# Tokens for compression stored once, the first position embeddings added in PSUM, the step to the second ones carried as an extra column

## The chip, the cores and the metric

The kernel runs on the 8 cores of one Trainium2 chip. Every core runs the same program on its own 128 of the 1024 tokens; nothing is exchanged between cores. The time of a run is the device time of the slowest core in microseconds (us), and the time of a kernel is the median of its runs. TensorE appears as PE (its weight loads as PEld), VectorE as DVE, ScalarE as ACT, GpSimd as POOL, and SyncE, which issues most DMAs, as SP.

## The reference

One decoder layer on x of 1 x 1024 x 1024 (float32): a projection, two attention mixers, gates, an output projection, a layer norm, and a squared-ReLU MLP. What matters here is the compression inside mixer A:

```python
idx = jnp.arange(n_c)[:, None] * 16 + jnp.arange(32)[None, :]      # n_c = 63 blocks of 32 tokens, every 16 tokens
k_cmp = compress_blocks(kc[:, idx], pos_k, w1k, w2k)               # the same for v
v_cmp = compress_blocks(vc[:, idx], pos_v, w1v, w2v)

def compress_blocks(blocks, pos, w1, w2):        # blocks (B, n_c, 32, G, 64), pos (32, 64), w1 (32, 64, 256)
    h = jax.nn.gelu(jnp.einsum('bclgd,ldf->bcgf', blocks + pos[:, None, :], w1))
    return jnp.einsum('bcgf,fd->bcgd', h, w2)
```

Block c takes tokens 16c to 16c+31, so its second 16 tokens are the first 16 of block c+1, but with another position embedding: token 16(c+1)+l is position l of block c+1 and position 16+l of block c.

## The kernel before

All eight cores hold the tokens rolled so that their own 128 come last. A float32 product is made of float32r halves: ACT copies an operand to its high part, DVE subtracts to get the low part, and `product` issues three matmuls (high by high, high by low, low by high). Weights come in units of up to 1 MB (`UNITS`), each split by ACT (`w_hi`, L725) and DVE (`w_lo`, L956) in two halves; raw and high parts lie in rings of slots, and the load of a unit (L619, on SP) waits for the unit that had its slot.

The order of the first third, on PE: eleven products on zeros (`stay_warm`, L1276); the projections kc and vc for all 1024 tokens, one 128-row part of x after another as it lands (L1299, units kv0 to kv3, accumulating into PSUM banks 0 to 3), with six more products on zeros behind each of the first two parts; the keys kb; the queries q0 to q3; the values from units v0 and v1, once for the turned first tokens and then in groups; the hidden layer of the compression from cmp_w1_0 to cmp_w1_3 (`hidden_piece`, 16 pieces); and then the attention with `project_kw`, `project_ks` and the gate pieces mixed in.

Between kc and vc and the hidden layer stand the blocks. `blocks(kind)` on DVE (L992) adds the positions to the tokens in PSUM and writes `cx_raw`, 128 partitions (parity of the position by 64 dimensions) x 16 tiles of positions x 128 blocks (2 groups by 64, the last of a group a zero); each of its four instructions for a kind writes 64 x 1008 elements. `blocks_high` (L754, ACT) and `blocks_low` (L998, DVE) split it, 128 x 2048 elements each. So each token is stored twice. In the program of DVE, `blocks(0)` stands between the splits of q3 and v0, `blocks(1)` and `blocks_low(0)` behind that of v1, and `blocks_low(1)` behind the first group of values.

From the pieces on, the order on each engine is the list `ORDER`, made when the program is built by `attention_order()`: for every step it has a cost (`work`), what it needs (`needs`) and the engine; it always places the ready step with the earliest start, where the steps in `eager` count as 0.1 to 0.3 later and ties go by the order of names in `engines`. The gelu is a chain through it: hidden_out (ACT L792) -> gelu_cube (three DVE steps, L1043 to L1047) -> gelu_tanh (ACT) -> gelu_end (DVE, last step L1053) -> gelu_turn (PE L1378) -> gelu_turned (ACT) -> compress (PE L1385, L1389) -> cmp_high (ACT) -> cmp_low (DVE L1057, L1059). The first turn of probabilities (turn 0, PE L1439) needs cmp_low, as they share PSUM banks.

## Time and profile before

| | us |
|---|---|
| median of 2 runs (lowest, highest) | 309.73 (309.03, 310.43) |
| the profiled execution, its own time | 309.21 |
| span of its slowest core (core 1), first to last instruction | 307.4 |
| spans of the other cores | 303.9 to 306.7 |
| PE busy on core 1 | 291.3 (95%) |
| PEld busy | 240.8 (78%) |
| DVE busy | 249.4 (81%) |
| ACT busy | 211.0 (69%) |
| POOL busy | 46.1 (15%) |
| chain that ended last: PE, DVE, DMA, ACT | 73%, 15%, 5%, 3% |
| of it DVE cx_raw L992, DVE cx_lo L998 | 3%, 1% |

The time of a run is 1.8 us above the longest span: that much lies around the instructions. A share of the chain is the time that the chain passes through a line; it is followed back from the last instruction through whatever released each step.

### The profile page before, as it was taken

Reading aid. Unit: us, or ns where it says so; the run is one execution under the profiler, and the core shown is the slowest. Engines: PE = TensorE matmul, PEld = TensorE weight load, DVE = VectorE, ACT = ScalarE, POOL = GpSimd, SP = SyncE. Lnnn points to the kernel's source line nnn. Section 1 sums busy time; section 2 is a strip of 40 time slices with the busy share of each in tenths; the row PEclk is TensorE's granted clock in tenths of the full one; section 3 lists DMA queues with packets and bytes.
Section 4 is the critical chain, followed back from the end, with each engine's and each line's share of the span. In section 5 each row is a group of like instructions: output and inputs, shape, how many; then the busy total and the mean of one; then the engine's idle time right before and its main releaser. Section 6 shows DMA issues by size and latency. Waiting matters only on the chain.

```text
span 307.4 us, 4306 instructions; the slowest of 8 cores (303.9 to 307.4 us)
## 1 busy us (share of the span) xinstructions
PE 291.3 (95%) x1556; PEld 240.8 (78%) x1556; DVE 249.4 (81%) x373; ACT 211.0 (69%) x329; POOL 46.1 (15%) x55
## 2 busy tenths in 40 slices
PE   8799995999999999999999999999999999999991
PEld 3488884999998887688878777657788888888880
DVE  2379679996986889999997992977989889889486
ACT  3376486465678598989799952617979779779430
POOL 4003000045011411883362000000000000000000
PEclk9999999999999999999999999999999999999997
DMA  6998699014894078303838999999999999995001
GB/s 161 311 344 254 255 299 328 4 68 168 243 272 141 0 248 300 140 2 136 280 130 255 308 334 329 355 343 346 346 337 302 317 345 345 332 329 210 0 0 68
DMA packets 14949, 71.37 MB, mean 232 GB/s; under 512 B 1424, under 2 KB 1696, under 8 KB 8528
## 3 DMA queue, kind: packets, MB, share of 16 engines
q1 hardware_dynamic: 14624, 70.36, 68.2%
q0 software_dynamic: 304, 0.74, 0.9%
q8 instruction: 12, 0.20, 0.2%
q14 instruction: 9, 0.07, 0.1%
HBM read 70.57 MB, written 0.52 MB: 231 GB/s over the span
## 4 chain that ended last, share of the span: by engine, by line
PE 73%; DVE 15%; DMA 5%; ACT 3%; issue 2%; POOL 1%; SPq 0%; DVEq 0%; ACTq 0%
PE ps L1251 46%; PE ps L1299 7%; PE ps L1586 4%; DVE w_lo L956 4%; PE ps L1452 4%; PE ps L1439 4%; DVE cx_raw L992 3%; DMA x_raw<-x_t 3%; PE ps L1424 2%; ACT w_hi L725 2%; DMA w_raw<-w_q 2%; DVE cx_lo L998 1%; PE ps L1617 1%; PE ps L1415 1%; DVE pt_lo L1098 1%
## 5 line engine op out<-in xcount | busy, mean ns | idle before, releaser
L956 DVE TENSOR_TENSOR w_lo<-w_raw,w_hi 128x1024 fp32r<-128x1024 f32 (+3 forms) x122 | 133.8, 1142 | 19.8 <-ACT w_hi L725 19.1
L725 ACT ACTIVATE w_hi<-w_raw 128x1024 fp32r<-128x1024 f32 (+3 forms) x122 | 113.0, 981 | 11.5 <-DMA w_raw<-w_q 7.2
L1251 PE MATMUL ps<-w_hi,turned_hi 128*128 128x512 f32 x64 | 25.9, 405 | 0.7 <-DVE turned_lo L1204 0.7
L1251 PE MATMUL ps<-w_hi,turned_lo 128*128 128x512 f32 x64 | 25.1, 392 | 0.0
L1251 PE MATMUL ps<-w_lo,turned_hi 128*128 128x512 f32 x64 | 25.0, 391 | 0.0
L1098 DVE TENSOR_TENSOR pt_lo<-ps,pt_hi 128x512 fp32r<-128x512 f32 (+1 forms) x32 | 21.2, 685 | 2.8 <-ACT pt_hi L825 2.6
L1251 PE MATMUL ps<-w_hi,u_hi 128*128 128x256 f32 (+1 forms) x96 | 21.7, 321 | 0.5 <-DVE u_lo L1222 0.5
L1251 PE MATMUL ps<-w_lo,u_hi 128*128 128x256 f32 (+1 forms) x96 | 21.5, 319 | 0.0
L1251 PE MATMUL ps<-w_hi,u_lo 128*128 128x256 f32 (+1 forms) x96 | 21.5, 318 | 0.0
L825 ACT ACTIVATE pt_hi<-ps 128x512 fp32r<-128x512 f32 (+1 forms) x32 | 18.1, 594 | 1.9 <-PE ps L1439 1.7
L1251 PE MATMUL ps<-w_hi,xh 128*128 128x256 f32 (+3 forms) x56 | 18.7, 335 | 0.2 <-DVE v_all L982 0.2
L1251 PEld LDWEIGHTS ps<-w_hi,u_hi 128*128 128x128 f32 x96 | 16.5, 188 | 2.8 <-DVE u_lo L1222 0.9
L1251 PE MATMUL ps<-w_hi,xl 128*128 128x256 f32 (+3 forms) x56 | 18.5, 330 | 0.0
L1251 PE MATMUL ps<-w_lo,xh 128*128 128x256 f32 (+3 forms) x56 | 18.5, 330 | 0.0
L1251 PE MATMUL ps<-xh,w_hi 128*128 128x320 f32 (+3 forms) x48 | 15.0, 340 | 3.1 <-DVE w_lo L956 3.1
L1007 DVE TENSOR_TENSOR xl<-x_raw,xh 128x1024 fp32r<-128x1024 f32 (+1 forms) x9 | 10.0, 1107 | 9.1 <-ACT xh L761 8.8
L1251 PEld LDWEIGHTS ps<-w_lo,u_hi 128*128 128x128 f32 x96 | 16.1, 189 | 1.4
L1251 PEld LDWEIGHTS ps<-w_hi,u_lo 128*128 128x128 f32 x96 | 16.1, 188 | 1.4
L702 POOL TENSOR_SCALAR p_wc<-p_wc,row_s,gate 128x640 f32<-128x640 f32 (+1 forms) x16 | 15.8, 1004 | 6.1 <-DVE row_s L1093 6.1
L761 ACT ACTIVATE xh<-x_raw 128x1024 fp32r<-128x1024 f32 (+1 forms) x9 | 8.7, 966 | 9.0 <-DMA x_raw<-x_t 9.0
L1251 PE MATMUL ps<-xh,w_lo 128*128 128x320 f32 (+3 forms) x48 | 14.8, 336 | 0.0
L1251 PE MATMUL ps<-xl,w_hi 128*128 128x320 f32 (+3 forms) x48 | 14.8, 336 | 0.0
(191 smaller groups left out, 651.6 us busy)
## 6 DMA issues: line engine op xcount, KB each, us to landing
w_raw<-w_up SPq DMA_DIRECT2D x16, 1024.0 KB, 17.5
w_raw<-w_down SPq DMA_DIRECT2D x16, 1024.0 KB, 19.0
w_raw<-w_gate SPq DMA_DIRECT2D x8, 1024.0 KB, 7.2
w_raw<-w_q SPq DMA_DIRECT2D x4, 1024.0 KB, 7.3
w_raw<-w_cmp_w SPq DMA_DIRECT2D x4, 1024.0 KB, 7.4
w_raw<-w_branch SPq DMA_DIRECT2D x4, 1024.0 KB, 6.3
w_raw<-w_out SPq DMA_DIRECT2D x4, 1024.0 KB, 14.1
x_raw<-x_t SPq DMA_DIRECT2D x7, 512.0 KB, 12.5
```

Source lines behind the costliest of these rows:

```text
L702: pool.tensor_scalar(row, row, row_s[:, c:c + 1], 1.0 if what == "swa" else gate[:, column:column + 1], ALU.mult, ALU.mult).then_inc(probs ...
L725: act.activation(hi_of(n)[:, tiles], unit(w_raw, RAW_SLOT, n)[:, tiles], ACT.Copy).then_inc(w_hi_ready, 1)
L825: act.activation(pt_hi[t % PT_RING][0:rows, :, :], ps[0:rows, T_BANKS[t % 2], :].rearrange("p (r q) -> p r q", r=R), ACT.Copy).then_inc(pt ...
L956: dve.tensor_tensor(lo_of(n)[:, tiles], unit(w_raw, RAW_SLOT, n)[:, tiles], hi_of(n)[:, tiles], ALU.subtract).then_inc(w_lo_ready, 1)
L992: dve.tensor_tensor(cx_raw[kind][rows, :, g * CB:(g + 1) * CB - 1], block_tokens(kind, g, parity), pos_t[rows, kind, :].unsqueeze(2).to_br ...
L1007: dve.tensor_tensor(xl[:, k, cols], x_raw[:, k, cols], xh[:, k, cols], ALU.subtract).then_inc(xl_ready, 1)
L1098: dve.tensor_tensor(pt_lo[t % PT_RING][0:rows, :, :], ps[0:rows, T_BANKS[t % 2], :].rearrange("p (r q) -> p r q", r=R), pt_hi[t % PT_RING] ...
L1251: done = pe.matmul(to, stat, moving[columns], start=first and n == 0, stop=last and n == 2)
L1299: done = pe.matmul(to, (hi_of if hi_w else lo_of)(n)[:, t, columns], (xh if hi_x else xl)[:, k, c], start=k == 0 and hi_w and hi_x, stop=k ...
L1439: done = pe.transpose(ps[0:rows, T_BANKS[t % 2], r * P:(r + 1) * P], probs(u)[:, r, at:at + rows], ident[:, :])
L1452: done = pe.matmul(ps[:, OUT_BANK, :], value_block(u, i)[0:rows], pt[t % PT_RING][0:rows, :, :].rearrange("p r q -> p (r q)"), start=first ...
L1586: done = pe.matmul(sum_part(i), turned[:, k, :], raw_of(n)[:, t, SUM_PARTS[i]], start=k == 0, stop=k == KT - 1)
```

## The change

Only 8 tiles of positions are stored, so each token once, with 64 blocks a group: `cx_hi` and `cx_lo` are now 128 x 8 x 129. The first 16 position embeddings are added to kc and vc in PSUM by PE: a float32 matmul with 16 contraction rows, 512 moving columns, for kc and for vc behind each of the first two parts of x, where the six products on zeros stood. ACT splits straight from PSUM (four 64 x 512 instructions a kind), DVE subtracts straight from PSUM (four more), and `cx_raw`, its adds and its zeroed edges go. For the second 16 positions, `hidden_piece` takes the same tokens one column further (columns 1 to 128), and column 128 holds the step between the two sets of embeddings; row 127 of the hidden layer then holds what the step gives. The units cmp_w1_0 and cmp_w1_2 now hold the second half of w1, and the other two the first half, with 127 stationary columns. After hidden_out, a new step `shared_add` on PE spreads row 127 over all rows (one float32 matmul, 512 columns), and DVE adds it to `g_in` ahead of the cube. The new steps are in the planner's tables. In the programs of ACT and DVE the splitting of the blocks moves ahead: kind 0 behind q1, kind 1 behind v0. A 16 KB DMA for the position rows is issued first on ACT, the identity is made on POOL ahead of its DMA issues, and four tiny instructions split the step.

```diff
-            "hidden_out": [0.48], "gelu_cube": [1.7], "gelu_tanh": [0.5], "gelu_end": [1.1], "gelu_turn": [0.43], "exp_table": [1.4], "sigmoid": [2.3, 0.95],
+            "hidden_out": [0.48], "shared_add": [0.86], "gelu_cube": [2.4], "gelu_tanh": [0.5], "gelu_end": [1.1], "gelu_turn": [0.43], "exp_table": [1.4], "sigmoid": [2.3, 0.95],
...
-    engines = {"pe": ("project_kw", "project_ks", "gelu_turn", "compress", "turn", "weigh", "scores", "piece", "branch_b", "branch_a"),
+    engines = {"pe": ("project_kw", "project_ks", "shared_add", "gelu_turn", "compress", "turn", "weigh", "scores", "piece", "branch_b", "branch_a"),
...
-                "hidden_out": lambda: {"piece": HIDDEN_PIECES}, "gelu_cube": lambda: {"hidden_out": 1},
+                "hidden_out": lambda: {"piece": HIDDEN_PIECES}, "shared_add": lambda: {"hidden_out": 1},
+                "gelu_cube": lambda: {"shared_add": 1},
...
-    cx_raw = [sb(f"cx_raw{i}", 131 + 8 * i, [P, CT, KV * CB]) for i in range(2)]
-    cx_lo = [sb(f"cx_lo{i}", 131 + 8 * i, [P, CT, KV * CB], F32R) for i in range(2)]
-    cx_hi = [sb(f"cx_hi{i}", 147 + 8 * i, [P, CT, KV * CB], F32R) for i in range(2)]
+    pos_rows = sb("pos_rows", 145, [CMP_STRIDE, 2, P])
+    pos_step = sb("pos_step", 146, [P, 2, CT // 2])
+    cx_lo = [sb(f"cx_lo{i}", 131 + 4.5 * i, [P, CT // 2, KV * CB + 1], F32R) for i in range(2)]
+    cx_hi = [sb(f"cx_hi{i}", 147 + 4.5 * i, [P, CT // 2, KV * CB + 1], F32R) for i in range(2)]
...
-                       ap=[list(rows.ap[0]), [2, CT], [CMP_STRIDE, CB - 1]])
+                       ap=[list(rows.ap[0]), [2, CT // 2], [CMP_STRIDE, CB]])
+    def block_columns(cx, kind, g, parity):
+        return cx[kind][parity * HEAD_DIM:(parity + 1) * HEAD_DIM, :, g * CB:(g + 1) * CB]
...
+        pool.memset(ident[:, :], 0.0).then_inc(ident_step, 1)
+        pool.wait_ge(ident_step, 1)
+        pool.affine_select(out=ident[:, :], in_=ident[:, :], pattern=[[-1, P]], compare_op=ALU.not_equal,
+                           fill=1.0, base=0, channel_multiplier=1).then_inc(ident_ready, 1)
         pool.dma_start(pos_t[:, :, :], cmp_pos).then_inc(pos_in, 16)
         pool.dma_start(w2[:, :, :], cmp_w2).then_inc(w2_in, 16)
         pool.dma_start(sink_row[:, :], sinks.partition_broadcast(P)).then_inc(sinks_in, 16)
         pool.dma_start(query[:, :], query_token).then_inc(query_in, 16)
-        pool.memset(ident[:, :], 0.0).then_inc(ident_step, 1)
-        pool.wait_ge(ident_step, 1)
-        pool.affine_select(out=ident[:, :], in_=ident[:, :], pattern=[[-1, P]], compare_op=ALU.not_equal,
-                           fill=1.0, base=0, channel_multiplier=1).then_inc(ident_ready, 1)
         pool.memset(eps[:, :], LN_EPS).then_inc(eps_ready, 1)
-        for kind in range(2):
-            blocks = cx_raw[kind][:, :, :].rearrange("p t (g c) -> p t g c", g=KV)
-            pool.memset(blocks[:, :, :, CB - 1:CB], 0.0).then_inc(edge_ready, 1)
...
-            act.wait_ge(cx_ready, 2 * KV * (kind + 1))
-            act.activation(cx_hi[kind][:, :, :], cx_raw[kind][:, :, :], ACT.Copy).then_inc(cx_hi_ready, 1)
+            act.wait_ge(unit_done, U["kb"])
+            for g in range(KV):
+                for parity in range(2):
+                    act.activation(block_columns(cx_hi, kind, g, parity), block_tokens(kind, g, parity),
+                                   ACT.Copy).then_inc(cx_hi_ready, 1)
+        act.dma_start(pos_rows[:, :, :], first_pos).then_inc(pos_rows_in, 16)
         for part, (k, cols) in enumerate(X_PARTS):
             if part == 0 or (k % 2 == 0 and k > 0):
                 split(U["kv0"] + k // 2)
             act.wait_ge(x_loaded[part], 16)
             act.activation(xh[:, k, cols], x_raw[:, k, cols], ACT.Copy).then_inc(xh_ready, 1)
-        for name in ("kb", "q0", "q1", "q2", "q3"):
+        act.wait_ge(pos_step_ready, 1)
+        for kind in range(2):
+            act.activation(cx_hi[kind][:, :, KV * CB], pos_step[:, kind, :], ACT.Copy).then_inc(pos_step_hi_ready, 1)
+        for name in ("kb", "q0", "q1"):
             split(U[name])
+        blocks_high(0)
+        split(U["q2"])
         act.wait_ge(unit_done, U["kb"] + 1)
         keys_high("swa", KB_BANK)
+        split(U["q3"])
         split(U["v0"])
+        blocks_high(1)
         act.wait_ge(unit_done, U["q1"] + 1)
         act.activation(q_rows[:, 0, :], ps[:, Q_BANK[0], :], ACT.Copy).then_inc(q_copied[0], 1)
         split(U["v1"])
         act.wait_ge(unit_done, U["q3"] + 1)
         act.activation(q_rows[:, 1, :], ps[:, Q_BANK[1], :], ACT.Copy).then_inc(q_copied[1], 1)
-        blocks_high(0)
         split(U["cmp_w1_0"])
...
-            if group == 1:
-                blocks_high(1)
...
-        def blocks(kind):
-            dve.wait_ge(pos_in, 16)
-            dve.wait_ge(edge_ready, kind + 1)
+        def blocks_low(kind):
+            dve.wait_ge(cx_hi_ready, 2 * KV * (kind + 1))
             for g in range(KV):
                 for parity in range(2):
-                    rows = slice(parity * HEAD_DIM, (parity + 1) * HEAD_DIM)
-                    dve.tensor_tensor(cx_raw[kind][rows, :, g * CB:(g + 1) * CB - 1], block_tokens(kind, g, parity),
-                                      pos_t[rows, kind, :].unsqueeze(2).to_broadcast([HEAD_DIM, CT, CB - 1]),
-                                      ALU.add).then_inc(cx_ready, 1)
-        def blocks_low(kind):
-            dve.wait_ge(cx_hi_ready, kind + 1)
-            dve.tensor_tensor(cx_lo[kind][:, :, :], cx_raw[kind][:, :, :], cx_hi[kind][:, :, :],
-                              ALU.subtract).then_inc(cx_lo_ready, 1)
+                    dve.tensor_tensor(block_columns(cx_lo, kind, g, parity), block_tokens(kind, g, parity),
+                                      block_columns(cx_hi, kind, g, parity), ALU.subtract).then_inc(cx_lo_ready, 1)
...
+        dve.wait_ge(pos_in, 16)
+        dve.tensor_tensor(pos_step[:, :, :], pos_t[:, :, CT // 2:CT], pos_t[:, :, 0:CT // 2],
+                          ALU.subtract).then_inc(pos_step_ready, 1)
         split(U["kb"])
+        for kind in range(2):
+            dve.wait_ge(pos_step_hi_ready, kind + 1)
+            dve.tensor_tensor(cx_lo[kind][:, :, KV * CB], pos_step[:, kind, :], cx_hi[kind][:, :, KV * CB],
+                              ALU.subtract).then_inc(pos_step_lo_ready, 1)
         dve.wait_ge(sinks_in, 16)
         dve.tensor_scalar(sink_neg[:, :], sink_row[:, :], -1.0, None, ALU.mult).then_inc(sink_neg_ready, 1)
         dve.wait_ge(query_in, 16)
         dve.tensor_scalar(seen[:, :], query[:, :], float(CMP_LEN - 1), None, ALU.is_ge).then_inc(seen_ready, 1)
-        for name in ("q0", "q1", "q2", "q3"):
+        for name in ("q0", "q1"):
             split(U[name])
-        dve.wait_ge(unit_done, U["kb"])
-        blocks(0)
+        blocks_low(0)
+        split(U["q2"])
+        keys_low("swa", KB_BANK)
+        split(U["q3"])
         split(U["v0"])
-        keys_low("swa", KB_BANK)
+        blocks_low(1)
         split(U["v1"])
-        blocks(1)
-        blocks_low(0)
         split(U["cmp_w1_0"])
         queries_low("swa")
...
-            dve.wait_ge(hidden_copied, 1)
+            dve.wait_ge(shared_added, 1)
+            dve.tensor_tensor(g_in[:, :], g_in[:, :], ps[:, SHARED_BANK, :], ALU.add).then_inc(gelu_step, 1)
+            dve.wait_ge(gelu_step, 1)
             dve.tensor_tensor(g_t[:, :], g_in[:, :], g_in[:, :], ALU.mult).then_inc(gelu_step, 1)
-            dve.wait_ge(gelu_step, 1)
+            dve.wait_ge(gelu_step, 2)
             dve.tensor_scalar(g_t[:, :], g_t[:, :], 0.044715, 1.0, ALU.mult, ALU.add).then_inc(gelu_step, 1)
-            dve.wait_ge(gelu_step, 2)
+            dve.wait_ge(gelu_step, 3)
...
-                stay_warm(6)
+                if part == 0:
+                    pe.wait_ge(ident_ready, 1)
+                    pe.wait_ge(pos_rows_in, 16)
+                for kind, bank in enumerate((KC_BANK, VC_BANK)):
+                    pe.matmul(ps[:, bank + part, :].rearrange("p (b l) -> p b l", l=CMP_STRIDE), pos_rows[:, kind, :],
+                              ident[0:CMP_STRIDE, 0:CMP_STRIDE].unsqueeze(1).to_broadcast(
+                                  [CMP_STRIDE, HALF // CMP_STRIDE, CMP_STRIDE]), start=False, stop=False)
...
-        pe.wait_ge(ident_ready, 1)
-        pe.wait_ge(cx_ready, 2 * KV)
+        pe.wait_ge(cx_lo_ready, 2 * KV)
...
+        def add_shared():
+            pe.wait_ge(hidden_copied, 1)
+            pe.matmul(ps[:, SHARED_BANK, :], ident[:, P - 1:P].to_broadcast([P, P]), g_in[:, :], start=True,
+                      stop=True).then_inc(shared_added, 1)
...
-            pe.wait_ge(cx_lo_ready, kind + 1)
+            pe.wait_ge(cx_lo_ready, 2 * KV * (kind + 1))
+            pe.wait_ge(pos_step_lo_ready, kind + 1)
+            first, rows = (1, P) if i % 2 == 0 else (0, P - 1)
             for tt in tiles:
                 weights_ready(n, tt)
-                t = (i % 2) * CT // 2 + tt
-                done = product([ps[:, HIDDEN_BANK, kind * CMP_HIDDEN:(kind + 1) * CMP_HIDDEN]], cx_hi[kind][:, t, :],
-                               cx_lo[kind][:, t, :], [hi_of(n)[:, tt, :]], [lo_of(n)[:, tt, :]], t == 0, t == CT - 1)
+                done = product([ps[0:rows, HIDDEN_BANK, kind * CMP_HIDDEN:(kind + 1) * CMP_HIDDEN]],
+                               cx_hi[kind][:, tt, first:first + rows], cx_lo[kind][:, tt, first:first + rows],
+                               [hi_of(n)[:, tt, :]], [lo_of(n)[:, tt, :]], i % 2 == 0 and tt == 0,
+                               i % 2 == 1 and tt == CT // 2 - 1)
...
-            found.append(tiles(w1[i // 2], (i % 2) * count * P, count, 0, cols))
+            found.append(tiles(w1[i // 2], (1 - i % 2) * count * P, count, 0, cols))
```

## Rows read from the trace of the kernel before

**Rows 1.** the waits of PE, core 1, 30 to 112 us

```profile
PE ps L1251 <- DVE w_lo L956: 3.1, 2, 1.8
PE ps L1251 <- DVE v_all L982: 0.2, 1, 0.2
```

**Rows 2.** PE in order of time, core 1: start us, us, what, [idle before <-releaser]

```profile
46.68 0.39 PE L1251 MATMUL ps<-w_hi,xl 128*128 128x512 f32 x1
...
52.50 0.45 PE L1251 MATMUL ps<-xh,w_hi 128*128 128x384 f32 x1 [1.34 <-DVE w_lo L956]
```

**Rows 3.** the chain that ended last, in order of time, core 1: start us, us, what

```profile
12.90 1.31 PE ps L1276 x6
...
33.32 6.01 DMA w_raw<-w_q
```

**Rows 4.** instructions of DVE by form, core 1, 0 to 112 us (xcount | busy us, mean ns)

```profile
L956 DVE TENSOR_TENSOR w_lo<-w_raw,w_hi 128x1024 fp32r<-128x1024 f32 x20 | 23.5, 1219 | 4.7 <-ACT w_hi L725 4.5
...
L992 DVE TENSOR_TENSOR cx_raw<-ps,pos_t 64x1008 f32<-64x1008 f32 x8 | 9.6, 1204 | 0.2
...
L998 DVE TENSOR_TENSOR cx_lo<-cx_raw,cx_hi 128x2048 fp32r<-128x2048 f32 x2 | 4.6, 2288 | 0.0
...
L964 DVE TENSOR_TENSOR k_slc<-ps,k_slc 64x512 fp32r<-64x512 f32 x6 | 4.1, 686 | 0.5 <-ACT k_slc L732 0.4
...
L956 DVE TENSOR_TENSOR w_lo<-w_raw,w_hi 128x816 fp32r<-128x816 f32 x4 | 3.9, 1004 | 0.1
...
L964 DVE TENSOR_TENSOR k_lo_swa<-ps,k_hi_swa 64x256 fp32r<-64x256 f32 x4 | 1.7, 422 | 0.1
```

**Rows 5.** the same of ACT, 14 to 112 us

```profile
L725 ACT ACTIVATE w_hi<-w_raw 128x1024 fp32r<-128x1024 f32 x21 | 20.9, 1052 | 7.2 <-DMA w_raw<-w_q 7.2
...
L732 ACT ACTIVATE k_slc<-ps 64x512 fp32r<-64x512 f32 x8 | 4.7, 593 | 3.4 <-PE ps L1251 3.2
```

**Rows 6.** the chain again, float32 products of 2 x 1024 columns

```profile
186.74 3.44 PE ps L1586 x12
```

**Rows 7.** span and granted clock of two cores

```profile
core 1: 307.4 us, clock 0.993
...
core 5: 306.7 us, clock 0.993
```

**Rows 8.** PE in order of time, core 5

```profile
48.15 0.41 PE L1251 MATMUL ps<-xh,w_hi 128*128 128x384 f32 x1 [1.10 <-DVE w_lo L956]
```

**Rows 9.** DVE, PE and ACT in order of time around the gelu, core 1

```profile
90.22 0.69 DVE L1053 TENSOR_TENSOR g_out<-g_u,g_in 128x512 f32<-128x512 f32 x1
...
92.89 0.60 PE L1378 MATMUL ps<-ident,g_out 128*128 128x128 f32 x4
```

**Rows 10.** the chain again, around the compressed keys, core 1

```profile
99.41 0.45 PE ps L1385 x4
99.85 1.02 PE ps L1389 x8
...
107.05 0.59 ACT k_slc L732
```

**Rows 11.** busy time of the engines in two stretches, core 1

```profile
core 1: us, PE busy (x) PEld busy (x) DVE busy (x) ACT busy (x) POOL busy (x), PEclk, DMA share, GB/s
0.00:10.00 10.00, 7.78 (x23) 3.44 (x23) 1.82 (x4) 2.63 (x4) 3.33 (x13) 1.00 0.71 185
120.00:150.00 30.00, 29.26 (x160) 24.02 (x159) 29.49 (x66) 27.00 (x54) 17.84 (x16) 1.00 0.35 124
```

**Rows 12.** PE in order of time, the start, core 1

```profile
1.18 4.88 PE L1276 MATMUL ps<-idle 128*128 128x512 bf16 x11 [1.18 <-DVE idle L1002]
...
11.06 0.47 PE L1299 MATMUL ps<-xh,w_hi 128*128 128x512 f32 x1 [2.11 <-ACT xh L761]
```

**Rows 13.** weight loads by form, core 1, whole span

```profile
L1251 PEld LDWEIGHTS ps<-w_hi,cx_hi 128*128 128x128 f32 x32 | 6.1, 192 | 0.3 <-issue 0.3
...
L1276 PEld LDWEIGHTS ps<-idle 128*128 128x128 bf16 x23 | 2.5, 120 | 5.1 <-issue 3.0 <-DVE idle L1002 1.2
```

25 lines of the change are left out of this document (15 added, 10 removed).

## The prediction

> **What bounds the kernel now.** The page by engine shows two busy ones, PE at 291.3 us and DVE at 249.4 us of a span of 307.4, and in the chain that ended last the two lines of the blocks on DVE (L992 and L998) hold 3% and 1%, some 12 us. Read alone, that promises several us. The waits of PE say how much of it PE can get back: from 30 to 112 us it waited 3.1 us in two pieces for DVE's `w_lo` and 0.2 us once for `v_all` [rows 1]. PE in order of time shows where: q3 is done at 46.9 (46.68 and some 0.23 for a product of 512 columns), the values begin 1.8 us late, and their second unit, v1, starts at 52.50 after another 1.34 [rows 2]. Between 53 and 107 us PE has work in front of it at nearly every moment; a DVE step on the chain there is late by a hair only. So the reader should see a DVE that is behind in one place, ahead of v0 and v1, and a PE that sets the pace on both sides of it. What the change does to the time is read from when v1 starts, and from what it adds to PE.
>
> **DVE and ACT, part by part.** Removed on DVE are eight adds at 1.204 and two subtractions at 2.288, 14.2 us [rows 4]. Added are eight subtractions of 64 x 512 from PSUM; the keys of the selected blocks have that form at 0.686, so 5.5 us [rows 4]. ACT's two large copies become eight of 64 x 512, at 0.593 each, 4.7 us [rows 5], about what goes. The four tiny instructions for the step stand where DVE and ACT wait for x and the q weights anyway, and kb, behind them, is needed 7 us later: nothing; without that cover under 1 us.
>
> Not the sum but the place counts, since half of the new work moves ahead of q2 and q3. The new chain starts when kv3 is done, for `blocks_high(0)` now waits for that. Kv3's end is 33.32, as the load of the last q unit starts there [rows 3]; with a shift of 0.4 (below) it is 33.7. ACT: 4 x 0.6 = 2.4, to 36.1. Then DVE without a gap: blocks_low(0) 4 x 0.69 = 2.75; q2 2 x 1.22 = 2.4; the swa keys 4 x 0.42 = 1.7; q3 2.4; v0 2 x 1.0 = 2.0; blocks_low(1) 2.75; the first half of v1 1.0 [rows 4]. That is 15.0, and with a handover v1 can start at 51.2 to 51.3, against 52.50 [rows 2]: **1.2 us gained**, not 3.1. Ahead of v1 there is even more block work than before, 5.5 us against 4.9 (one kind's adds); the gain is that half of it now falls into the 4.5 us that DVE idled for the high parts of weights [rows 4]. On the way q3's first half is ready at 36.1 + 2.75 + 2.4 + 1.7 + 1.2 = 44.2, and PE wants it a quarter of the q's time ahead of 46.9, at 44.2 plus the shift of 0.4: just in time. ACT ends its own list (blocks, q2 at 2 x 1.05, keys, q3, v0, blocks, v1 [rows 5]) some 2 us ahead of DVE. The wait of 0.2 at `v_all` goes too, as both `blocks_low` are done by then: 1.4 in all.
>
> **What is added on PE.** First, behind the second part of x, six bf16 products on zeros lie on the chain at 1.31 us [rows 3]; their place is taken by two float32 matmuls of 512 columns. Float32 work ran at 3.44 us for 2 x 1024 columns [rows 6], so 0.86 for 512, and 1.72 for two: 0.4 later. That 16 contraction rows instead of 128 make it cheaper has no row; bounds 0.4 x 2 (two) = 0.8 and 1.72 (no help from the few rows), taken at the latter, the nearest row. Behind the first part PE sat idle for 2.11 us anyway [rows 12], so the two there are free as long as the position rows land within some 11 us; they are 16 KB issued first on ACT. The shift of 0.4 is contained in the 51.2 above. Second, `shared_add` is one such matmul: **0.86 on PE**, in a stretch in which PE never rests. Its DVE add is 0.7 and lies in DVE's idle time behind 92 us. The hidden layer keeps its 96 products of 256 columns. On core 1: -1.4 + 0.86 = -0.5.
>
> **What the planner does with the longer gelu.** `shared_add` waits for hidden_out (0.48 and 0.2), while `project_kw` is ready 0.2 late by its eager term; by the table's costs the latter's key is earlier by 0.05, so it goes first, and PE comes to `shared_add` one block of 7 us later. At present the gelu is done at 90.9 and PE turns it at 92.89 [rows 9]: a slack of 2 us that this cannot live on. The cube then runs behind `project_kw`, the turn behind the first half of ks, and `compress` (0.45 + 1.02) behind the second half, which ends at 107.05 now [rows 10]. In us: 107.05 - 1.4 + 0.86 - 1.47 = 105.0 for the end of ks, 106.5 for compress, and after four small copies and subtractions (four of 64 x 256 would be 1.7 [rows 4]; they are smaller, I take 1.1) turn 0 at 107.6, 0.6 later than now. The last keys are split 2 us sooner in exchange, and gate pieces fill PE meanwhile. Bounds of this on the whole: 0 and +1.3; I take 0, as DVE, now idle just before 107, gets the keys' work early.
>
> **Other cores.** Core 5 is only 0.7 us behind core 1 [rows 7], and its wait at v0 was 1.10 [rows 8] where core 1's was 1.8; its gain at v1 is smaller by that, 0.6, and it would end where it did, at 306.7 to 306.9. Core 1 ends at 306.9. So the slowest core gains 0.5. Against the profiled execution's 309.21 that is 308.7; the median of the runs, 309.73, lies 0.5 above that execution, and **the forecast is 309.2**.
>
> **Two rules against two rows.** The new copies read PSUM in steps of 16 elements. DVE's adds do so already: from 512 to 1008 elements it took 0.518 us more, 1.04 ns an element, with the step in the longer form only [rows 4]; the step costs DVE nothing. For ACT no row has one. The Trainium skill (SBUF — State Buffer, "Door 1: The DMA port swizzle") says of PSUM that any pattern that is not contiguous slows an access down markedly, in its words for matmuls. The DVE row does not agree with a general form of it. If ACT paid double, 0.6 more for each of eight, the chain above would lose 2.4 ahead of kind 0 and start kind 1 late as well, v1 at 54.6, and the time would be 309.73 + 2.1 - 0.2 + 0.86 = 312.5: a rival.
>
> Half of the hidden products now load 127 stationary columns. A load of 128 float32r columns is in the trace at 192 ns, one of 128 bf16 columns at 120 ns [rows 13]. The Trainium skill (TensorE: Matmul & The Clock Gate, "Weight-path perf modes — Fast Weight Load (FWL) and DoubleRow") has the fast load only for exactly 128 columns that are not float32. The rows give the float32r load no such speed, so there should be nothing to lose; if there is, 48 loads become slower by about the difference, 72 ns, all of it on PE: 3.5 us, 312.7.
>
> **The rivals.**
> 1. *Forecast*, v1 starts 1.2 sooner, PE pays 0.86: 309.2 (its own range 308.3 to 310.2). Chance 0.63.
> 2. *Slower, by the compressed keys*: turn 0 waits for cmp_low, and from 120 to 150 us DVE is busy 29.49 of 30 [rows 11], so a late start of the attention is not made up. Turn 0 0.6 later and 0.6 of cmp_low pushed into the full stretch give +1.2: 310.9 to 311.0. It decides if the turns, not the gate pieces, are what PE lacks at 110 us. Against it: the keys are ready sooner. 0.16.
> 3. *The chain is right about DVE*: all of 3.3 comes back, less 0.86: 307.3. It needs the new block work to be half of what I have ahead of v1. 0.09.
> 4. *TensorE's clock*: the first eleven products of 512 columns took 4.88 us, 0.44 each, the pace of 1.2 GHz, though the granted clock reads 1.00 in that stretch [rows 11, 12], and six later ones 1.31, 0.22 each, that of 2.4 [rows 3]. If PE falls to the lower pace because two matmuls on 16 rows stand where six full ones did, the six products behind the gap cost 1.3 and the two float32 ones 1.7 more: 312.2. Against it: the busy time there is no shorter than before. 0.05.
> 5. *Strided copies on ACT*, 312.5: 0.03. *Slow 127-column loads*, 312.7: 0.04.
> That the change doesn't do what it says (the blocks still on the path because the wait for kv3 comes late) is part of 2 and 3.
>
> **How the numbers follow.** Cases 1 to 3 hold 0.88; the range runs from the edge of case 3 to just past case 2: 307.3 to 311.4. About 2% (6 us) is what a measurement of this kernel can tell from no change. None of the cases reaches it; slower by that needs two of the last three together, faster nothing that I can see. Chances: faster 0.01, within 0.96, slower 0.03.
>
> **What the changed profile would show.** The step is right if DVE's block subtractions take 0.69 and ACT's copies 0.60; if PE starts v1 with kv3's end + 17.5; if PE still waits for `w_lo` there, 1.5 to 2 us, and no longer at v0; if two float32 matmuls fill 1.7 us ahead of the third part of x; if `shared_add` runs directly behind `project_kw` and `compress` behind the second half of ks. It is wrong if PE waits for kb or q2, if products behind the first parts come 0.44 apart, if PEld rows of 127 columns are longer than 192 ns, or if PE waits anew between 107 and 120 us.

## The result: slower by 0.8%, and the profile after

| | before | after |
|---|---|---|
| median of all runs (lowest, highest) | 309.50 (307.81, 343.92), 33 runs | 311.44 (310.33, 330.39), 34 runs |
| ratio after to before, 95% interval | | 1.0082 [1.0060, 1.0105] |
| profiled execution, its own time | 309.21 | 311.46 |
| span of its slowest core | 307.4 | 309.6 |

Slower by 0.8%, some 2.5 us; the interval leaves 1 out. The forecast was 309.2 in a range of 307.3 to 311.4. In some executions part of the cores runs at a lower clock whatever the kernel, and on the chip of the first four experiments all executions did: ratios are taken from executions without this, such cores are left out of every reading, and the stretches of those four are read from cores 4 to 7, which it spares there between about 64 and 182 us.

DVE lost what it was to lose. The block work, by form over core 1's whole span (xcount | busy us, mean ns of one | idle before), answers to [rows 4, 5, 13]:

```profile
L1002 DVE TENSOR_TENSOR cx_lo<-ps,cx_hi 64x512 fp32r<-64x512 f32 x8 | 5.5, 689 | 3.1 <-ACT cx_hi L760 2.9
...
L760 ACT ACTIVATE cx_hi<-ps 64x512 fp32r<-64x512 f32 x8 | 4.8, 599 | 1.8 <-PE ps L1310 1.6
...
L1262 PEld LDWEIGHTS ps<-w_lo,cx_hi 128*128 128x128 f32 x16 | 3.0, 189 | 0.0
...
L1262 PEld LDWEIGHTS ps<-w_hi,cx_lo 128*127 128x127 f32 x16 | 3.0, 188 | 0.0
```

Eight subtractions of 0.689 us each where there were 14.2 us of adds and subtractions, eight copies of 0.599 us each, and loads of 127 columns as long as those of 128 (188 and 189 ns).

PE in order of time on core 1 shows where v0 and v1 begin, beside [rows 2] (start us, us, what, [idle before <-releaser]):

```profile
47.07 0.33 PE L1262 MATMUL ps<-xh,w_hi 128*128 128x384 f32 x1
...
51.34 0.44 PE L1262 MATMUL ps<-xh,w_hi 128*128 128x384 f32 x1 [2.02 <-DVE w_lo L968]
51.62 0.34 PE L1262 MATMUL ps<-xl,w_hi 128*128 128x384 f32 x1
51.79 0.34 PE L1262 MATMUL ps<-xh,w_lo 128*128 128x384 f32 x1
...
52.84 0.48 PE L1262 MATMUL ps<-xh,w_lo 128*128 128x384 f32 x1
53.12 0.52 PE L1262 MATMUL ps<-xh,w_hi 128*128 128x384 f32 x1
53.44 0.52 PE L1262 MATMUL ps<-xl,w_hi 128*128 128x384 f32 x1
```

v0 no longer waits, and v1 starts at 51.34 instead of 52.50, as forecast. Then comes something that the trace of before does not have: from 53.12 the same products stand 0.32 us apart instead of 0.17, the pace of 1.2 GHz for 384 columns and no longer that of 2.4. The stretches of two cores say the same (column order as in [rows 11]; the last but two is the granted clock). Core 1, then core 4, which waited 1.77 at the same place, and last core 1 of the kernel before:

```profile
50.00:60.00 10.00, 8.66 (x54) 8.67 (x55) 4.44 (x5) 3.75 (x9) 0.00 (x0) 0.83 0.42 156
60.00:70.00 10.00, 10.00 (x73) 10.00 (x72) 6.53 (x21) 5.31 (x18) 2.79 (x2) 1.00 0.27 52
```

```profile
50.00:60.00 10.00, 8.22 (x64) 8.15 (x64) 4.99 (x7) 4.23 (x12) 0.00 (x0) 1.00 0.41 149
```

```profile
50.00:60.00 10.00, 8.66 (x64) 8.34 (x63) 9.72 (x11) 3.63 (x10) 0.00 (x0) 1.00 0.37 134
```

On cores 0, 1, 3 and 5 the granted clock is 0.83 in this stretch, and from v1's start to the first hidden product it takes 22.14 to 22.17 us; on the other four the clock is 1.00 and it takes 20.64. So 1.5 us are lost on each core that it hits, and core 1's first hidden product stands at 73.48, where it was at 73.53 before.

The second loss is behind the hidden layer. The chain that ended last, in order of time, core 1 (start us, us, what):

```profile
92.91 0.87 PE ps L1392 x2
93.78 0.02 issue
93.80 0.70 DVE g_in L1052
...
96.40 0.73 DVE k_wc L976
...
98.87 0.83 DVE k_wc L976
...
99.73 0.44 DVE g_u L1062
...
100.93 0.66 PE ps L1400 x4
```

and PE there, where gelu's transpose, the compress product and turn 0 begin, and one wait that has grown:

```profile
92.74 1.02 PE L1392 MATMUL ps<-g_in,ident 128*128 128x512 f32 x2
...
100.93 0.66 PE L1400 MATMUL ps<-ident,g_out 128*128 128x128 f32 x4 [1.23 <-DVE g_out L1064]
...
107.74 0.60 PE L1407 MATMUL ps<-g_turned,w 128*128 128x128 f32 x4
...
111.26 0.92 PE L1461 MATMUL ps<-ident,p_swa 128*128 128x128 f32 x7
...
125.03 0.91 PE L1437 MATMUL ps<-k_wc,q_st_nsa 128*128 128x320 f32 x4 [1.13 <-DVE m_neg L1093]
```

Before gelu is finished, DVE makes the window keys' low parts, four of 0.73 to 0.83 (`kw_low`), and PE runs out of work: 1.23 us for `g_out`. The gelu's transpose comes at 100.93 against 92.89 before [rows 9], turn 0 at 111.26 against 106.85.

In the kernel before the last of these waits was in two pieces, 0.70 together (core 1):

```profile
124.91 1.80 PE L1415 MATMUL ps<-k_wc,q_st_nsa 128*128 128x320 f32 x8 [0.43 <-DVE m_neg L1082]
126.98 0.91 PE L1415 MATMUL ps<-k_wc,q_st_nsa 128*128 128x320 f32 x4 [0.27 <-DVE m_neg L1082]
```

To see both losses apart, two marks on PE are enough: the first hidden product (the first matmul on `cx_hi`) and the first transpose of `merged`, far behind, where all orders are alike again. Between them lie 111.1 to 111.2 us before and 113.2 to 113.3 after, on each of eight cores. **This stretch is 2.1 us longer on every core.** Below it is called the stretch between the marks; a third mark, kb's first product, stands for the end of kv3. The waits of PE in the stretch (those over 0.15 us, core 4) add up to 1.4 before and to 2.55 after.

### The profile page after: what moved, and what is told of

It is laid out like the page before. It is cut to its first block, busy times and chain, and to the rows that moved or that the text cites. A ratio compares the mean times of both kernels' runs of the same rounds, so it can differ in the third digit from the quotient of the medians.

```text
span 309.6 us, 4319 instructions; the slowest of 8 cores (307.5 to 309.6 us)
## 1 busy us (share of the span) xinstructions
PE 294.2 (95%) x1554; PEld 242.6 (78%) x1554; DVE 242.0 (78%) x375; ACT 212.9 (69%) x337; POOL 42.8 (14%) x53
## 4 chain that ended last, share of the span: by engine, by line
PE 76%; DVE 13%; DMA 4%; ACT 4%; issue 3%; DVEq 0%; SPq 0%; ACTq 0%
PE ps L1262 47%; PE ps L1310 7%; PE ps L1614 4%; PE ps L1474 4%; PE ps L1461 4%; DVE w_lo L968 3%; DMA w_raw<-w_v 2%; ACT w_hi L729 2%; PE ps L1446 2%; PE ps L1437 2%; DMA x_raw<-x_t 2%; PE ps L1645 1%; PE ps L1319 1%; DVE p_slc L1093 1%; DVE k_slc L976 1%
## 5 line engine op out<-in xcount | busy, mean ns | idle before, releaser
L1262 PEld LDWEIGHTS ps<-w_hi,turned_hi 128*128 128x128 f32 x64 | 12.0, 188 | 2.9 <-DVE turned_lo L1215 1.0
```

The costliest lines, as they stand in the source:

```text
L1262: done = pe.matmul(to, stat, moving[columns], start=first and n == 0, stop=last and n == 2)
```

## The experiments

**The step's addition taken out.** No `shared_add`, no add into `g_in`, the planner's costs as before.

```diff
-            dve.wait_ge(shared_added, 1)
-            dve.tensor_tensor(g_in[:, :], g_in[:, :], ps[:, SHARED_BANK, :], ALU.add).then_inc(gelu_step, 1)
-            dve.wait_ge(gelu_step, 1)
+            dve.wait_ge(hidden_copied, 1)
```

> The changed kernel without shared_add: no matmul that spreads row 127, no add to g_in, and the planner's tables for the gelu as before, so the order behind the hidden layer is that of the kernel before. It leaves out of the compressed tokens the part of the second positions that the step column carries. Between the first hidden product and the end of the span the kernel before took 233.8 to 233.9 us on every core and the changed one 235.9 to 236.5. Theory A (the longer gelu is the loss: 0.87 of PE for the matmul and 1.23 of PE's wait for g_out): 233.9 +- 0.2, and the time falls by about 2.1 us against the changed kernel, to a ratio of 1.001 +- 0.002 against the kernel before. Theory B (the stored-once layout costs in the hidden layer itself, by 127-column loads or by shifted reads): this stretch stays above 235.5.

Measured: 111.0 to 111.1 us between the marks, the 111.1 to 111.2 of the kernel before. The time is 322.52 (8 runs) beside 322.38 (11 runs) of the kernel before on that chip. The expectations of the first four speak of the stretch up to the end of the span; it can't be read here (236.2 us on core 5), as the granted clock of cores 4 to 7 is 0.81 for some 15 us or more behind 182 us.

**Only the longer gelu, in the kernel before.** The blocks with positions stay; `shared_add`, the add on DVE and their costs in the planner come in.

> The kernel before with only the longer gelu: shared_add on PE and the add on DVE, with the planner's tables of the change, everything ahead as before. (Row 127 comes from an all-zero block here, so it adds zeros.) Theory A: from the first hidden product to the end 236.0 +- 0.3 in place of 233.8, ratio against the kernel before 1.007. If the loss needs the rest of the change too (theory B), this stretch stays below 234.5 and the ratio below 1.003.

Measured: 113.41 to 113.48 between the marks (time 324.58, 11 runs, 2.2 above the kernel before), and the same wait on core 5:

```profile
92.09 1.02 PE L1380 MATMUL ps<-g_in,ident 128*128 128x512 f32 x2
...
100.28 0.66 PE L1388 MATMUL ps<-ident,g_out 128*128 128x128 f32 x4 [1.23 <-DVE g_out L1057]
```

These two settle it from both sides: the longer gelu alone (product, add and table entries), without anything of the new blocks, is the whole loss behind the hidden layer.

**Gelu's end ahead of the window keys' low part, and the row of the step ahead of the window keys.** Two orders, one edit each:

```diff
-                "kw_low": lambda: {"kw_high": 1},
+                "kw_low": lambda: {"kw_high": 1, "gelu_end": 1},
```

```diff
-             "project_kw": -0.2,
+             "project_kw": -0.5,
```

> The changed kernel with one more need in the planner: kw_low waits for gelu_end, so that DVE ends the gelu ahead of the four key subtractions of 0.83 us. Theory A1 (PE's wait of 1.23 for g_out is one part of the loss, and PE's own work is what counts): that wait goes, and 1.0 to 1.3 us of the 2.15 come back; the first turn of probabilities comes earlier by the same 1.2, at about 4.4 us minus 1.2 behind the kernel before's. Theory A2 (the late compressed keys set a late start of the attention, in which DVE is full): the first turn stays behind compress and the second half of ks, more than 3 us later than before, so at least 1.5 of the 2.15 stay.

> The changed kernel with project_kw's eager term at 0.5 in place of 0.2, so that shared_add goes ahead of project_kw and the gelu ends while PE projects the window keys. PE pays 0.87 and a wait of about 0.4 for hidden_out instead of 1.23 for g_out. Theory A1: from the first hidden product to the end 235.1 to 235.3, so 0.8 to 1.0 better than the changed kernel. Theory A2 (the time of the first turn counts): the first turn moves from 4.4 us later than before to about 1.3 later, and the stretch falls to 234.5 or lower. If moving kw's and ks's splitting closer to the attention costs DVE, it stays at 236.

Measured: 324.10 and 324.61 (8 runs each). In the first the wait of 1.23 is gone, and one of the same size stands at turn 0 (core 5):

```profile
111.40 1.06 PE L1461 MATMUL ps<-ident,p_swa 128*128 128x128 f32 x8 [1.20 <-DVE v_cmp L1070]
```

Between the marks 113.29 to 113.33: theory A1's 1.0 to 1.3 did not come back, and A2 has its number, though not its reason, as the second order shows. In the second, turn 0 comes 2.7 us sooner after the first scores (23.3 against 26.0), and the marks stay 113.1 to 113.3 apart: neither theory had that, only the last sentence of what was expected. The wait of 1.23 is gone there too, and others stand in its place, two ahead of the compressed scores and one for the gates (core 4):

```profile
127.04 0.91 PE L1437 MATMUL ps<-k_wc,q_st_nsa 128*128 128x320 f32 x4 [0.72 <-DVE m_neg L1093]
128.68 0.91 PE L1437 MATMUL ps<-k_wc,q_st_nsa 128*128 128x320 f32 x4 [0.73 <-DVE m_neg L1093]
...
165.69 0.47 PE L1262 MATMUL ps<-w_hi,xoh 128*128 128x512 f32 x1 [0.78 <-ACT sig L859]
```

The waits of PE between the marks still add up to 2.6 in the first and 2.4 to 2.8 in the second. So to take away this one wait, or to bring turn 0 forward, does not shorten the stretch; neither order is a repair.

**v1's split ahead of the value blocks.** On both engines kind 1 moves one place back:

```diff
@@ ScalarE
         split(U["v0"])
-        blocks_high(1)
...
         split(U["v1"])
+        blocks_high(1)
@@ VectorE
         split(U["v0"])
+        split(U["v1"])
         blocks_low(1)
-        split(U["v1"])
```

> The changed kernel with one thing moved: on ScalarE and VectorE the compressor's value blocks (kind 1) are copied and subtracted behind the split of v1 instead of ahead of it. Theory A (TensorE waits 1.75 to 2.02 us for the low part of v1, and it is this long stop that lets the granted clock fall on some cores while v1 runs, which costs those cores 1.6 us more): the wait at v1 shrinks to 0.8 or less, every core runs v1 at the full clock (384-column products 0.17 us apart), and first hidden product minus the end of kv3 drops from 40.4 to about 38 on the cores where the clock fell and from 39.1 to about 38 on the others; the hidden layer to the merged transpose stays 113.2; in all 1 to 2.5 us faster than the changed kernel (against the kernel before about 1.000 to 1.005). Theory B (the clock falls there for a reason that has nothing to do with the wait, such as the load of all eight cores): wait gone but the 384-column products still 0.32 apart on some cores. Theory C: the wait only moves on to the first value product, which needs the same blocks, and the total stays that of the changed kernel.

Measured: 308.03 (10 runs), ratio to before 0.9956 [0.9918, 0.9994]. v1 follows v0 without a stop on all cores, clock 1.00 (core 1):

```profile
47.86 0.34 PE L1262 MATMUL ps<-xh,w_lo 128*128 128x384 f32 x1
48.04 0.35 PE L1262 MATMUL ps<-xh,w_hi 128*128 128x384 f32 x1
```

The end of kv3 to the first hidden product is 36.5 to 37.7, most at 36.6, where the theory said 38. The marks are still 113.2 to 113.3 apart: the loss behind the hidden layer is still in it, and the kernel is some 0.4% faster than before all the same, though its interval barely leaves 1 out.

**The stop filled, not shortened.**

```diff
             n, t = U["v0"] + k // (KT // 2), k % (KT // 2)
+            if k == KT // 2:
+                stay_warm(9)
             weights_ready(n, t)
```

> The changed kernel with nine products of zeros on TensorE between v0 and v1, in the place of the 1.75 to 2.02 us in which it waits for the low part of v1. Nothing else moves, v1 still cannot start earlier. Theory A (the stop itself lets the granted clock fall): clock 1.00 in v1 on every core, first hidden product minus the end of kv3 about 39.1 to 39.3 on all eight cores instead of 40.4 on half of them, up to 1.3 us less on the slowest core. Theory B (the stop has nothing to do with it): some cores still run v1's products at 0.32 us and keep 40.4.

Measured: 310.34 (10 runs), ratio 1.0032 [0.9998, 1.0067]; clock 1.00 and 20.6 from v1 to the first hidden product, on all eight cores. One may not rest on that count alone: with the stop left open at 1.75 to 1.81, the next kernel's profile shows no fall either, and that of the one after it a single one.

**The positions' products replaced by zeros.**

```diff
-                for kind, bank in enumerate((KC_BANK, VC_BANK)):
-                    pe.matmul(ps[:, bank + part, :].rearrange("p (b l) -> p b l", l=CMP_STRIDE), pos_rows[:, kind, :],
-                              ident[0:CMP_STRIDE, 0:CMP_STRIDE].unsqueeze(1).to_broadcast(
-                                  [CMP_STRIDE, HALF // CMP_STRIDE, CMP_STRIDE]), start=False, stop=False)
+                stay_warm(6)
```

> The changed kernel with the four products that add the first 16 positions (two behind each of the first two parts of x, 0.95 us each) replaced by the kernel before's two times six products of zeros (the first 16 positions are left out of the result). Theory A (these products stand on TensorE's path at the start): the end of kv3 comes 0.6 to 1.2 us earlier, mean over the cores, and the whole kernel is that much faster than the changed one. Theory B (the start is set by x landing, TensorE has time to spare there): the end of kv3 and the total stay as in the changed kernel, within 0.3 us.

Measured: 311.01 (10 runs), ratio 1.0045 [1.0004, 1.0085]. The chain at the start, changed kernel and then this one, core 1 of each:

```profile
8.58 1.91 PE ps L1319 x4
10.49 1.59 PE ps L1310 x6
12.08 1.91 PE ps L1319 x4
```

```profile
8.34 1.31 PE ps L1287 x6
9.65 1.39 PE ps L1310 x6
11.05 1.31 PE ps L1287 x6
```

A float32 product over 16 rows and 512 columns takes some 0.95 (1.91 for two), and where x lands early both places are on the path. The mean end of kv3 is 31.5, against 32.5 to 32.6 in three kernels on the same chip that keep the positions (v1's split first, the filled stop, the planner's durations below). But the first hidden product comes at 71.0 on the mean and at 71.4 in the kernel with the filled stop: six of eight cores now wait 0.4 to 1.2 us for the low part of q3 instead. Of the 1.0 to 1.1 us at the start 0.3 to 0.4 arrives, less than theory A had. (The means are over eight cores of one execution each.)

**The planner given the trace's durations.**

```diff
-    work = {"project_kw": [6.4], "project_ks": [5.2] * 2,
+    work = {"project_kw": [7.04], "project_ks": [5.46] * 2,
...
-            "ks_high": [0.48] * 4 * KV, "ks_low": [0.6] * 4 * KV, "kw_high": [1.3], "kw_low": [1.6],
-            "hidden_out": [0.48], "shared_add": [0.86], "gelu_cube": [2.4], "gelu_tanh": [0.5], "gelu_end": [1.1], "gelu_turn": [0.43], "exp_table": [1.4], "sigmoid": [2.3, 0.95],
-            "gelu_turned": [0.48], "compress": [0.9], "cmp_high": [0.32], "cmp_low": [0.4],
+            "ks_high": [0.48] * 4 * KV, "ks_low": [0.6] * 4 * KV, "kw_high": [2.9], "kw_low": [3.4],
+            "hidden_out": [0.6], "shared_add": [0.95], "gelu_cube": [2.65], "gelu_tanh": [0.6], "gelu_end": [1.2], "gelu_turn": [0.55], "exp_table": [1.4], "sigmoid": [2.3, 0.95],
+            "gelu_turned": [0.6], "compress": [1.5], "cmp_high": [0.55], "cmp_low": [0.5],
```

> The changed kernel with the order's planner given the durations that its trace shows (window keys 7.04 instead of 6.4 on TensorE, their high part 2.9 and low part 3.4 instead of 1.3 and 1.6, the gelu steps 2.65, 0.6 and 1.2, the compress product 1.5, and so on); the instructions are the same, only their order changes, and the transpose of gelu goes behind both halves of the selected keys. Theory A (the loss behind the hidden layer is the TensorE idle in front of gelu's transpose and at the first turn, 1.2 and 1.1 us, and an order that knows the durations fills it): the wait of 1.23 for g_out goes, hidden layer to merged transpose 112.0 instead of 113.25. Theory B (the chain through the compressed keys to the first turn is what costs, wherever the transpose stands): the wait of 1.23 goes, a new one of about the same size comes up later, and the stretch stays 113.0 to 113.5 or gets longer, as turn 0 is 0.5 to 2 us later still.

Measured: 310.00 (10 runs), ratio 1.0010 [0.9970, 1.0050]; between the marks 112.12 to 112.30. On core 1 the transpose follows without a wait, with a smaller one behind it:

```profile
102.53 0.60 PE L1400 MATMUL ps<-ident,g_out 128*128 128x128 f32 x4
...
104.95 0.38 PE L1446 MATMUL ps<-k_hi_swa,q_st_swa 128*128 128x256 f32 x1 [0.65 <-DVE m_neg L1093]
```

Gelu's transpose stands later than ever, and the stretch is 1.0 to 1.1 shorter: theory A holds, nearly to its number. The waits of PE in the stretch (core 4) fall from 2.55 to 2.0, some half of the gain; where the other half comes from, and which of the table's new entries does it, no run takes apart.

**Both repairs, and two further orders with them.**

> The changed kernel with both repairs: the value blocks behind the split of v1 on ScalarE and VectorE, and the planner given the durations of the trace. Theory A (the two losses are separate, one lies ahead of the hidden layer and one behind it, so the gains add): first hidden product minus the end of kv3 36.6, hidden layer to merged transpose 112.2, together 1.1 us below the first repair alone, about 306.9 (against the kernel before about 0.992). Theory B (what one repair gives the other takes back, since high and low parts of the weights then arrive with less lead): the stretch behind the hidden layer stays above 112.8 and the time at 308.

> The same two repairs, and the window keys held back by 0.5 us of priority, so that the row of the step is added as soon as the hidden layer is out and gelu runs beside the window keys; the compress product then stands between the halves of the selected keys and turn 0 comes some 2.5 us earlier than with the two repairs alone. Theory A (TensorE's work and its idle time set the end, not turn 0): the hidden layer to the merged transpose is 112.0 to 112.6, no better than with the two repairs alone although turn 0 is earlier. Theory B (the first turn sets the end): 110 to 111, below 306.

> The same as the kernel with both repairs, and the low part of the window keys placed behind gelu's end on VectorE. Theory A (TensorE's idle time in front of gelu's transpose is already gone with the planner's new durations, so nothing is left for it): transpose and compress product a little earlier, hidden layer to merged transpose within 0.4 of the kernel with both repairs. Theory B (the chain through gelu still limits): 0.6 to 1.2 us less.

Measured, on one chip (in brackets behind the ratio its 95% interval, then the number of executions that it rests on):

| kernel | ratio to before | between the marks | end of kv3 to first hidden product |
|---|---|---|---|
| both repairs | 0.9941 [0.9917, 0.9966], 4 | 112.18 to 112.24 | 36.5 to 38.9 |
| and window keys held back | 0.9964 [0.9937, 0.9991], 8 | 113.06 to 113.14 | 36.5 to 37.5 |
| and kw_low behind gelu's end | 0.9923 [0.9898, 0.9948], 3 | 112.29 to 112.34 | 36.6 to 37.3 |

In the stretches the gains add: 36.6 ahead of the hidden layer and 112.2 behind it. The last has the lowest ratio, some 2.4 us below the kernel before and, ratio by ratio, 4 to 5 us below the changed one (whose ratio is 1.0082, and 1.0057 on this chip, below). It and the first are not told apart. Holding back the window keys makes turn 0 earliest of the three, and loses 0.9 between the marks, where theory A had the stretch no longer than 112.6: the second time that turn 0 is not what counts.

**A like move in the kernel before.** There it is the window's keys, not the blocks, that stand ahead of v1's low part.

```diff
         split(U["v0"])
-        keys_low("swa", KB_BANK)
         split(U["v1"])
+        keys_low("swa", KB_BANK)
         blocks(1)
```

> The kernel before with one thing moved: on VectorE the low part of v1 is made right behind that of v0, ahead of the low part of the window's key blocks. It tells how much of the first repair's gain needs the change at all. Theory A (the 1.34 us wait at v1 is the four subtractions that stand ahead of it): that wait goes to 0.3 or less, the wait at v0 for the raw blocks (0.5 to 1.75) stays, first hidden product minus the end of kv3 37.9 to 39.0 instead of 39.2 to 40.4, time about 308.4 (ratio 0.995 to 0.997). Theory B (v1 waits for its transfer or its high part): wait and time stay.

Measured: 309.57 (12 runs), ratio 1.0017 [0.9990, 1.0043]; end of kv3 to first hidden product 39.0 to 42.8. Theory A named the right queue and got the outcome wrong. Core 4, and then core 1:

```profile
45.48 0.41 PE L1251 MATMUL ps<-xh,w_hi 128*128 128x384 f32 x1 [0.48 <-DVE w_lo L956]
...
65.52 0.45 PE L1251 MATMUL ps<-w_hi,xh 128*128 128x408 f32 x1 [1.66 <-DVE v_all L982]
```

```profile
48.50 0.66 PE L1251 MATMUL ps<-xh,w_hi 128*128 128x384 f32 x1 [3.48 <-DVE w_lo L956]
```

v1 no longer waits, and six cores wait for `v_all` instead, 1.64 to 2.32: with 14.2 us of block work still in its queue, DVE is behind at whatever PE wants next. On cores 1 and 7, which stopped 3.48 and 2.72 ahead of v0, the clock fell, in a kernel that has nothing of the change; on core 6, which stopped 2.34, it did not. So this move by itself gains nothing in a kernel whose DVE has not been relieved. Whether another order would, and what the kernel before gains from the planner's measured durations (its table has the same 1.6 for `kw_low`), was not run; a part of the 0.6 to 0.8% of both repairs may be had without the change.

**Does the stop make the clock fall?** The changed kernel again as control, the same with three memsets on DVE ahead of v1's low part (LONGER is 3), and that one with its stop filled.

```diff
         blocks_low(1)
+        for i in range(LONGER):
+            dve.memset(g_t[:, :], 0.0).then_inc(longer, 1)
+            dve.wait_ge(longer, i + 1)
         split(U["v1"])
@@ TensorE, in the last of the three only
+            if k == KT // 2:
+                stay_warm(16)
```

> The changed kernel itself, unaltered, as the control on the chip of the next two. Expected: about 1.006 to 1.010 of the kernel before; a stop of 1.75 to 2.0 us ahead of v1 on every core, and on some of them, not on all, the granted clock falls behind it (v1 to the first hidden product 22.15 us instead of 20.64).

> The changed kernel with three memsets of a scratch tile ahead of the low part of v1 on VectorE, some 0.5 us each, so that TensorE's stop ahead of v1 grows from about 1.8 to about 3.3 us. Theory A (the stop makes the clock fall, more surely the longer it is): the clock falls on most or all of the eight cores, v1 to the first hidden product is 22.1 or more there, and the time goes up by the 1.5 of the stop and by up to 1.5 more on cores that were spared before: 1.013 to 1.018 of the kernel before. Theory B (the fall comes by chance or from the load of the other cores): it shows on as many cores as in the control, and the time goes up by no more than 1.5 us.

> The same three memsets, and sixteen products of zeros on TensorE in the place of its stop ahead of v1. v1 cannot start earlier than in the kernel with the long stop. Theory A: no core shows a fallen clock, v1 to the first hidden product is 20.6 to 20.7 on all eight, and the kernel is 1.2 to 2.0 us faster than the one with the long stop. Theory B: the same time as the one with the long stop, within 0.3.

Measured on one chip:

| kernel | stop ahead of v1 | cores on which the clock fell | v1 to first hidden product | ratio to before, 95% interval |
|---|---|---|---|---|
| changed kernel | 1.75 to 2.39 | 2 of 8 | 20.62 to 20.64; 22.17, 22.18 | 1.0057 [1.0025, 1.0090] |
| long stop | 3.73 to 4.25 | 8 of 8 | 22.15 to 23.36 | 1.0163 [1.0107, 1.0219] |
| long stop, filled | 0.28 to 0.31 | 0 of 5 (cores 0, 1, 5, 6, 7) | 20.63 | 1.0069 [1.0038, 1.0100] |

The long stop on core 1, its first products and its stretch, and then the same of the filled one:

```profile
53.48 0.69 PE L1267 MATMUL ps<-xh,w_hi 128*128 128x384 f32 x1 [3.77 <-DVE w_lo L970]
53.96 0.52 PE L1267 MATMUL ps<-xl,w_hi 128*128 128x384 f32 x1
```

```profile
50.00:60.00 10.00, 6.52 (x26) 6.53 (x27) 6.06 (x8) 2.10 (x3) 0.00 (x0) 0.66 0.41 143
```

```profile
48.08 3.63 PE L1292 MATMUL ps<-idle 128*128 128x512 bf16 x16
51.99 0.45 PE L1267 MATMUL ps<-xh,w_hi 128*128 128x384 f32 x1 [0.28 <-DVE w_lo L970]
```

```profile
50.00:60.00 10.00, 9.71 (x70) 8.60 (x69) 4.92 (x6) 2.64 (x9) 0.00 (x0) 1.00 0.29 99
```

v1 starts 19.94 after the end of kv3 in both (core 0 of the one, core 1 of the other); only what PE did meanwhile differs, and the ratios, from 5 and 7 executions, differ by 0.0094, some 2.9 us (their intervals do not touch; the edges leave 0.2 to 5.6), more than the 1.2 to 2.0 that theory A had. Its mechanism holds: the stop makes the clock fall. At the changed kernel's own length it is a draw, core by core: 7 of 32 cores over the four profiles with that stop (the changed kernel twice, the replaced zeros, the planner's durations), 2 of 12 in the first, third and fourth experiment, at 1.82 and 1.87, and 0 of 32 over the four with v1's split first, which have no stop there. The length of the stop alone does not decide it: on core 1 of the kernel before, stops of 1.75 and 1.34 stand within 5.4 us [rows 1, 2] and the clock stays at 1.00. What decides it stays open.

## Why the prediction was wrong

It said 308.7 for the profiled execution and got 311.46. Core 1, the slowest before, closes the account: the first hidden product was due 1.4 before its old place of 73.53, at 72.1, and came at 73.48; behind it 0.86 were to be added, and 2.1 were. That makes 1.4 and 1.2 of the 2.8.

- **"DVE and ACT, part by part"** had the costs and the place right: 0.689 and 0.599 for 0.686 and 0.593, v1 at 51.34 for 51.2 to 51.3, and a stop of 2.02 there for 1.5 to 2. That v1 is met so closely is in part luck, as two small errors cancelled: kv3 ended at 33.3 on core 1, not 33.7, and v1 came 18.0 behind it, not 17.5, as handovers and a wait of 0.3 for ACT's copies stood in DVE's list. That wait hangs on a transfer that the working leaves out: ACT's copies of kind 1 stand behind the split of v0, for whose weights it waited 1.74, until 43.2; the chain that ended last passes there through 7.00 us of that load. And on cores 0, 2, 4 and 6 q3, called just in time, missed by 0.5 to 0.7.
- **The step that failed: "What the planner does with the longer gelu".** Its order was right up to a point, `shared_add` behind `project_kw`, `compress` behind the second half of ks. "I take 0" was not: I took the planner's word for how long DVE's steps are. It has `kw_low` at 1.6 where it takes 3.3, and `kw_low` stands between gelu's cube and gelu's end, so PE waits 1.23; the wait of 0.70 around 125 us grew to 1.13. With 0.87 for the product itself, and less two waits of 0.24 and 0.23 that went, that is the 2.1 measured. Turn 0 came 4.4 later, not 0.6. So the step cost 1.2 beside the product, inside its own bounds of 0 and 1.3, and 0 was taken. With the trace's durations in the table 1.0 of this comes back; that it is `kw_low`'s entry is likely and not shown, as all were changed together.
- **The step that was missing**: I forecast the stop ahead of v1 and costed it at its own length. Behind it the clock fell and took 1.5 more on the cores hit, which ate the 1.4 won. The trace of before has a stop of 1.75 and no fall [rows 1, 2], and I read that as safe; stops of 1.75 to 2.39 fall on 7 of 32 cores. The Trainium skill (TensorE: Matmul & The Clock Gate, "HAM oscillation — how this bites in real kernels") describes a kernel whose work behind each wait for data starts at the lower rate. The long stop agrees, with 8 of 8 cores.
- **The start** was mis-sized, and by little in the end. The products take 0.95, not 0.86, and those behind the first part of x, which I called free by core 1's 2.11 us of idle time [rows 12], are on the path where x lands early: kv3 ends 0.9 later on the mean of the eight cores (32.07 to 32.93), where 0.4 was forecast. But the replaced zeros show that only 0.3 to 0.4 of this reaches the hidden layer, since q3's low part is late without it.
- **The rivals.** Number 2, slower by the compressed keys, gave 310.9 to 311.0 and comes nearest in size; its mechanism, a late turn 0 that is not made up, falls: turn 0 2.7 us earlier changed nothing. Number 3 was out of reach with this order; with v1's split first the wait does go. Number 4 put a fallen clock at the start, where it did not fall in this profile. It can: on core 4 of the filled long stop, which is not among the five read above, the granted clock is 0.54 from 10 to 20 us, behind stops of 0.41 and 0.77 us, and kv3 ends at 37.6. Whether the new products have a part in that no run shows. Numbers 5 and 6 fall: the copies with the step of 16 took 599 ns, and the loads of 127 columns took 188 ns. So a general form of the Trainium skill's sentence on PSUM (SBUF — State Buffer, "Door 1: The DMA port swizzle"), which is on matmuls, does not hold for ACT here either.

## What to carry to other kernels

Taking work off an engine that is behind in one place paid here only with an order that uses it: the same edit is 0.8% slower than before as it was made, and 0.4 to 0.8% faster with one unit's split moved and the durations of one planner table corrected. When a chain gets longer under a list scheduler (a planner that places the ready step with the earliest start), put the measured durations of its neighbours into its table before you cost the order at nothing. And a forecast stop of TensorE is not priced at its length alone: half as long as the stop that cost the clock on eight of eight cores, it still cost it on 7 of 32.

## What the hardware showed unexpectedly

- The granted clock fell at stops of 1.75 to 2.39 us on 7 of 32 cores, at 3.73 to 4.25 on 8 of 8, and with no stop there on 0 of 32; each fall cost 1.5 to 2.7 us. With the long stop filled by sixteen products of zeros (3.63 us) it fell on none of the five cores read, and with the changed kernel's stop filled by nine on none of eight.
- A float32 product that contracts over 16 rows is no cheaper than one over 128: 1.91 us for two of 512 columns against 0.87 for one.
- PSUM read in steps of 16 elements costs DVE (689 ns for 64 x 512) and ACT (599 ns) next to nothing beside unstrided reads of that size, 686 and 593 ns [rows 4, 5].
